# Expert stage of an HGRN2 and mixture-of-experts layer: the transposes of the activation placed one weight chunk earlier in TensorE's queue

## What was changed

The wait for `act_ok` and the two transposes stand behind chunk 1 of the next block instead of behind chunk 2. Two chunks are then queued ahead of them and three behind; nothing is added or taken away.

```diff
@@ -1539,7 +1539,7 @@
                     pe.wait_ge(S["xta_ok"], i * 2 + (par + 2))
                     for pos in range(AHEAD):
                         z_chunk(z_next, 1 - par, pos, i * 16 + (par * 16 + 16))
-                        if pos == 2:
+                        if pos == 1:
                             pe.wait_ge(S["act_ok"], i * 2 + (par + 1))
                             for s in range(2):
                                 last = tr(ps[6][:, s * P:(s + 1) * P], act_a[:, s * P:(s + 1) * P], ident[:, :])
```

## The computation

```python
def block_ffn(args):
    tok, e = args
    z = h[tok] @ w1[e] + b1[e]                 # 1024 -> 2048
    z_glu, z_lin = jnp.split(z, 2, axis=-1)
    z_glu = jnp.minimum(z_glu, SWIGLU_LIMIT)
    z_lin = jnp.clip(z_lin, -SWIGLU_LIMIT, SWIGLU_LIMIT)
    act = z_glu * jax.nn.sigmoid(SWIGLU_ALPHA * z_glu) * (z_lin + 1.0)
    return act @ w2[e] + b2[e]                 # 1024 -> 1024
```

## Baseline

| | |
|---|---|
| time, median of 3 runs | 1738.32 us (1737.53 to 1740.42) |
| time of the profiled execution | 1740.42 us |
| its span | 1738.6 us |
| PE busy | 1556.8 us, 90% |
| PEld / DVE / ACT / POOL busy | 44% / 37% / 21% / 11% |
| HBM read | 483.07 MB |
| mean granted TensorE clock | 0.946 |
| first to last transpose of an activation (L1545) | 603.5 to 1686.1 us |

### Profiler output for the unedited kernel

How to read it: one execution, slowest core, us unless ns; L and a number is a source line. 1 busy time by engine, 2 the same in 40 slices (tenths; PEclk the granted TensorE clock), 3 DMA queues, 4 the chain that set the end, 5 groups by cost and what they waited for, 6 DMA issues and landing times.

```text
span 1738.6 us, 41756 instructions
## 1 busy us (share of the span) xinstructions
PE 1556.8 (90%) x15131; PEld 769.1 (44%) x15131; DVE 641.1 (37%) x2029; ACT 369.3 (21%) x778; POOL 189.4 (11%) x255
## 2 busy tenths in 40 slices
PE   3999999999699498999899989999897989999990
PEld 1788888886435132333233333333232323333330
DVE  2615777776274421223222222222221313222227
ACT  3415455555111010111111111111010111111112
POOL 1000000000010111111111111111010111111110
PEclk9999999999689699999899999999999989999995
DMA  8302111213934999893987989999989989999866
GB/s 362 99 1 68 54 48 51 70 51 135 364 124 172 401 415 417 324 368 153 415 348 311 417 329 370 382 417 395 399 339 416 391 357 385 417 388 417 322 262 241
DMA packets 125722, 495.26 MB, mean 285 GB/s; under 512 B 12985, under 2 KB 45977, under 8 KB 90786
## 3 DMA queue, kind: packets, MB, share of 16 engines
q1 hardware_dynamic: 117442, 478.13, 69.0%
q0 software_dynamic: 8256, 16.81, 2.6%
HBM read 483.07 MB, written 17.57 MB: 288 GB/s over the span
## 4 chain that ended last, share of the span: by engine, by line
PE 64%; DMA 18%; SPq 9%; DVE 5%; issue 3%; ACT 1%; DVEq 0%; POOLq 0%; ACTq 0%
PE ps L1514 23%; PE ps L1558 11%; DMA big_b<-in_moe_w 8%; DMA arena<-in_moe_w 7%; PE ps L1259 5%; PE ps L1260 5%; PE ps L1261 5%; SPq L378 5%; PE ps L1461 3%; SPq L372 3%; PE ps L1352 2%; DMA arena<-in_mod_w 1%; PE ps L1506 1%; PE ps L1545 1%; DMA xv_t<-in_mod_w 1%
## 5 line engine op out<-in xcount | busy, mean ns | idle before, releaser
L1514 PE MATMUL ps<-arena,rows 128*32 128x512 f32 x2728 | 334.4, 608 | 10.2 <-DMA arena<-in_moe_w 9.8
L1514 PE MATMUL ps<-big_b,rows 128*32 128x512 f32 x2688 | 324.6, 600 | 8.3 <-DMA big_b<-in_moe_w 8.3
L1191 DVE TENSOR_SCALAR rows<-ps 128x256 f32<-128x256 f32 x84 | 35.7, 425 | 641.4 <-ACT rows L752 388.2
L1558 PE MATMUL ps<-arena,rows 128*32 128x256 f32 x2688 | 161.7, 390 | 19.9 <-DMA arena<-in_moe_w 19.7
L1558 PE MATMUL ps<-big_b,rows 128*32 128x256 f32 x2688 | 161.5, 389 | 19.0 <-DMA big_b<-in_moe_w 18.8
L1514 PEld LDWEIGHTS ps<-arena,rows 128*32 128x32 f32 x2728 | 78.9, 110 | 160.9 <-issue 128.4
L1514 PEld LDWEIGHTS ps<-big_b,rows 128*32 128x32 f32 x2688 | 77.5, 110 | 153.0 <-issue 129.7
L1558 PEld LDWEIGHTS ps<-arena,rows 128*32 128x32 f32 x2688 | 80.4, 112 | 84.6 <-DMA arena<-in_moe_w 25.7
L1558 PEld LDWEIGHTS ps<-big_b,rows 128*32 128x32 f32 x2688 | 80.3, 112 | 83.6 <-DMA big_b<-in_moe_w 25.8
L1259 PE MATMUL ps<-aT_hi,wh_hi 128*128 128x512 f32 x256 | 101.2, 395 | 0.0
L1261 PE MATMUL ps<-aT_hi,wh_lo 128*128 128x512 f32 x256 | 99.7, 390 | 0.0
(11 more groups left out here) (326 smaller groups left out, 1943.7 us busy)
## 6 DMA issues: line engine op xcount, KB each, us to landing
arena<-in_moe_w SPq DMA_DIRECT2D x192, 1024.0 KB, 14.0
big_b<-in_moe_w SPq DMA_DIRECT2D x192, 1024.0 KB
ring_t<-in_hg_w_in SPq DMA_DIRECT2D x32, 512.0 KB, 3.9
arena<-in_mod_w SPq DMA_DIRECT2D x8, 1024.0 KB, 18.8
arena<-yrows SPq DMA_DIRECT2D x4, 2048.0 KB, 14.2
ring_t<-in_mod_w SPq DMA_DIRECT2D x3, 2048.0 KB, 17.1
x_sb<-in_x SPq DMA_DIRECT2D x2, 2048.0 KB, 13.0
arena<-in_hg_w_in SPq DMA_DIRECT2D x4, 1024.0 KB, 18.5
```

Of the source, the lines that this page charges most:

```text
L1191: me.link(V.tensor_scalar(lin, ps[2 + par][:, NW:2 * NW], 1.0 + LIMIT, 1.0 - LIMIT, ALU.min, ALU.max))
L1514: last = mm(bank[q * G:(q + 1) * G, :], XT[:, pos * G:(pos + 1) * G], w[:, :, q * NW:(q + 1) * NW], start=(pos == 0), stop=False)
L1558: last = mm(y[q * G:(q + 1) * G, 0:NW], aT2[:, a * P + m * G:a * P + (m + 1) * G], w2_slot(par, m, a)[:, q * NW:(q + 1) * NW], start=False ...
```

## Forecast, written ahead of the run

The prediction took TensorE's nearly unbroken matmuls to bound the expert stage. 84 blocks x 0.4 us of stall make 34 us, less a third 22 us, so 1738.3 + 22 = 1760 us, between 1748 and 1770.

## Timing with the edit

The kernel now needs 0.66% more time.

| | before | transposes one chunk earlier |
|---|---|---|
| median | 1739.12 us (6 runs, 1737.08 to 1740.67) | 1750.30 us (6 runs, 1744.62 to 1751.71) |
| span of the profiled execution | 1738.6 us | 1749.0 us |
| PE busy | 1556.8 us | 1558.1 us |
| first to last transpose (L1545) | 1082.5 us | 1093.4 us |

The kernel became slower by 11.2 us: ratio 1.0066, 95% interval 1.0052 to 1.0081. The work is the same, and 10.9 us of the difference in span, which is 10.4 us, arise between the first and the last transpose of an activation.

A forecast was written before the change was run, and what follows sets the result against it.

The forecast's parts named there:

- Both terms of the sum: Expert stage: 84 blocks x 0.4 us stall = 34 us gross, less a third swallowed by waits for weights, leaving 22 us.
- That the slack is smaller than a chunk: TensorE's queue before the transposes: activation ready 0.57 us ahead of their weight load, less than one chunk of 0.92 us.
- The size of one stall: TensorE's wait for the activation in each block: 0.35 us, about 0.4 with the semaphore's passing; 34 us over 84 blocks.
- The part that waits for weights swallow: Where TensorE waits for expert weights anyway, a stall ahead is swallowed: a third off 34 us, leaving 22 us.
- That the chunk moved behind the transposes buys nothing: Behind the transposes: the transposed activation's copy already had two chunks and slot matmuls to hide behind; no gain.
- The way to no loss: Expert stage: weight stream sets the pace so widely that it swallows nearly all stalls; time stays 1740 us, chance 0.04.

## Review

### Why the prediction was right in the direction and high in the size

Forecast were 1760 us, with a range of 1748 to 1770, and a loss of 22 us; measured were 1750.30 us and a loss of 11.2 us. The time lies in the range, 2.3 us above its lower end. Both terms of the sum, the stall and the part of it that comes back, were off in the same direction, so no error made up for another.

**The main cause.** The kernel became 11.2 us slower (1739.12 to 1750.30 us) because TensorE's in-order queue now reaches the wait for the activation before VectorE has finished it. With the activation made ready one VectorE step earlier, and the transposes at their new place, the kernel took 1738.63 us, that of the kernel before; with the same earlier activation and the old place it took 1737.61 us. So the new order by itself, with its later release of one weight buffer, costs nothing that these runs resolve. Each of the 65 blocks that wait for no weights became 0.32 us longer on the mean, 20.7 us together, and the 18 that wait for weights gave 9.8 us of it back.

**That the slack is smaller than a chunk: right.** The prediction read that the activation was ready 0.57 us before the transposes and that a chunk is longer than that. In the trace of the kernel after, the weight load of the transposes starts 0.05 us after VectorE's last step, and a wait of 20.1 us in 76 pieces has appeared there that did not exist before.

The Trainium skill, in "Perfetto Trace Analysis", section "Per-engine timelines", has the reported end of a VectorE instruction ahead of the moment at which its semaphore is visible to the other engines. The 0.05 us here are in keeping with it.

**The size of one stall: somewhat too high.** It was put at 0.4 us, and over the 84 blocks at 34 us. The prediction took a chunk for a third of the 2.76 us of three chunks, 0.92 us. But two chunks take 1.90 us in the trace of the kernel after, so a chunk takes 0.86 us, and 0.18 us stand once at the end of such a row. With the activation made ready early, TensorE arrives behind two chunks 2.05 us after the bias matmuls begin, where the prediction has 1.99 us. For the passing of the semaphore it added 0.05 us, for which it named no row; in the block shown of the kernel after it is 0.05 us. The block that it read is also of the longer kind: the blocks of the two buffer sets alternate, and their undisturbed steps grew by 0.28 and by 0.35 us. The stall in the undisturbed steps was 0.32 us on the mean, which over 83 steps is 26 us. With all weight reloads left out, so that nothing could hide it, moving the transposes cost 22.8 us (1649.66 to 1672.46 us).

**The part that waits for weights swallow: too small, and the larger miss.** The prediction took off a third. It reasoned from the chain's shares and had no count of what a block with waits gives back. Counted from bias to bias, 65 undisturbed steps lose 20.7 us together, and 18 steps with waits for weights give 9.8 us back. Against 26.4 us, had all 83 lost 0.32 us, that is 15.6 us returned, 59%; by the pair without reloads, 11.6 of 22.8 us, 51%. So half and more came back, and 22 us of forecast loss became 11.

**How it comes back.** Where a new expert's weights come late, the transfers run without a break (412 GB/s before, 413 after) and set the time. A TensorE that arrives later waits less: its waits for weights fell from 56.6 to 45.7 us. TensorE's busy time in the 18 steps with late weights fell too, from 247.6 to 244.3 us, and in one of them the same eight matmuls took 1.59 us before and 1.07 us after, at a higher granted clock. That this came of the change is not shown: with the early activation, and no loss of time, the busy time in these steps was 247.0 us for the old place and 252.2 us for the new one, while the steps took 305.0 and 304.1 us against the 304.6 of the kernel before. The return is not whole: in the block about 850 us the late slices let TensorE go on 0.75 to 0.78 us later than before, so a part of the lag is passed on to the transfers. That this is so because the refill of a buffer begins only when TensorE has read it was argued from the program and not measured apart.

**That the chunk moved behind the transposes buys nothing: right.** The copy of the transposed activation had time to spare before, and no wait of the second projection for it stands among the waits of either kernel.

**The way to no loss: it did not hold.** It had the weight stream set the pace so widely that nearly all the stalls vanish. 65 of 83 steps have no such wait, and each of them keeps its loss.

### What to carry to other kernels

In an in-order queue the place of a wait is judged by slack against the length of the piece that is moved: here 0.57 us of slack against a 0.86 us chunk gave a stall of about 0.3 us in every block, although no work was added. Price a repeated small stall in two sums, over the iterations that run undisturbed and over those that end in a wait on another resource, and count both in the trace of before; here 18 disturbed steps of 83 gave back half of the whole. And compare block to block at an instruction that the change did not move.

### What the runs showed of the hardware

- A weight load shows idle time even where nothing is waited for: 0.84 us before the transposes of the activation, 69.6 us before 83 of them in the run with the early activation and the old place, and the same 0.84 us before those of the block's input. A wait must be read as the excess over that, 1.19 - 0.84 us, or from the matmul rows.
- Where transfers set the pace, the granted clock changes from trace to trace and the time hardly does: over the 18 steps with late weights TensorE was busy for 247.6 us in the kernel before and for 252.2 us with the early activation and the new place, and the steps took 304.6 and 304.1 us. A gain of clock in one stretch of one trace is therefore not yet an effect of a change.
- The row of a group of matmuls is longer than their share of the queue: three chunks show 2.76 us and two show 1.90 us, so one takes 0.86 us and not 0.92.
